# A scan that takes two chunks at a time, a convolution gate copied out of its PSUM bank, and an output panel asked for earlier

## The chip, the cores and the metric

The kernel runs as one program on the 8 cores of a Trainium2 chip. The cores do not talk to each other; each computes one eighth of the tokens with all of the weights. The time is device microseconds of the slowest core. Cores 0 to 3 are one die, cores 4 to 7 the other. On each core five engines have an instruction queue of their own and work through it strictly in order: PE (matmul), DVE (vector), ACT (scalar), POOL, and SP (here only transfers). They meet at semaphores. PE writes its results to PSUM, eight banks of 128 partitions by 512 floats; the kernel names them `ps0` to `ps7`.

## The reference, cut to what matters

One layer: a SwiGLU block, a mixer, a second SwiGLU block. Only the mixer is touched. With `h` the normed input:

```python
q, k, v, g, lr_f, lr_b, cb, cc, ch = split(h @ w_in)
# head group A: gated linear attention, forward and backward
o = scan(q, k, v, decay_f, s0_f) + flip(scan(flip(q), flip(k), flip(v), flip(decay_b), s0_b))
o_gla = rmsnorm(o) * gla_norm * silu(g)          # 4 heads
# head group B: short gated convolution
u = cc * ch
o_conv = cb * (w[0] * u[t-1] + w[1] * u[t] + w[2] * u[t+1])
mix = concat(o_gla, o_conv) @ w_out
```

The scan is done in chunks of 128 tokens. A chunk's output is the sum of a state part (q against the state before the chunk, one per direction) and a local part (the masked scores q k of the chunk against v).

## The kernel before, in words

A core holds 2048 tokens as 4 blocks (`blk`) of 512 columns; a block is 4 chunks. Every engine's order is the order in which the Python code records operations: there is no scheduler. A `Tile` carries the dependencies; a PSUM bank is one tile, so whoever writes any part of a bank waits for the last reader of any other part.

The mixer goes in this order. `chain(0, ...)` runs the state recurrence of heads 0 and 1 over all chunks (POOL, DVE and ACT work on 128x128 states). `core(0, ...)`, called **scan pass 0** here so that it is not taken for a core of the chip, produces these heads' outputs chunk by chunk. Then `chain(1)` and `core(1)` (**scan pass 1**) do the same for heads 2 and 3. In all four, `filler(n)` puts independent work between the steps. Its list holds 72 **units** of eight 128x512 matmuls each, in fixed order: 16 gate units (`g_unit`), 48 convolution units (`conv_unit`: for 4 channel groups j, 4 blocks, 3 parts), and the 8 output units of block 2 (`wout_unit(2, d)`). A rate of 1.25 means that five units go to four calls. `keep` units are held back for the end.

In a scan pass (line 1118) the loop takes one chunk a turn: `filler`; `scores(c + 1)`, four matmuls with 64 contracted rows into banks 4 and 5, followed by one DVE product with the mask into `at0` or `at1`; `pv_state(c)`, four matmuls with 64 rows into banks 6 and 7; `pv_local(c)`, four matmuls with 128 rows into the same banks, which read the masked scores. After the last chunk of a block `onorm_a` reads banks 6 and 7: a Square on ACT and a DVE product for each of two heads. One turn later, behind that turn's units, `onorm_b` does for both heads a matmul with ones, then Ln and Exp on ACT, then a product on POOL (in the last block of pass 1 on DVE) that makes the gated output `sg` which the output units read.

A convolution triple is parts 0, 1, 2 of one (j, blk). Part 0's bank is copied to `cu` by ACT at once. After part 1, `make_u` multiplies `cu` by the bank (DVE), scales the result by the middle tap (ACT Identity), and two tiny POOL instructions set row edges. `taps` is recorded one unit after part 2: two DVE multiply-adds for the outer taps, then a DVE product with part 2's bank, the gate. That last product reads the bank itself, so the bank stays taken until then. Units and `onorm_b` matmuls share banks 0 to 3 in a ring (`rbank`): each takes the bank used four allocations ago.

`load_wo(i)` issues the transfer of output panel i (512 KB, two output units each) from POOL's queue. Panels 2 and 3 are issued together behind the last convolution unit.

Of the kernel before, what the change touches and what calls it, by code (L numbers as in the profile page):

```python
# [13 lines left out]
NB = 4  # L14
# [141 lines left out]
def build_program():  # L156
# [28 lines left out]
    with es:  # L185
# [782 lines left out]
        def conv_unit(j, blk, part):  # L968
# [9 lines left out]
            pb = ps[:, b, :].rearrange("p (r t) -> p r t", t=64)  # L978

            def make_u():  # L980
                tt("dve", up[:, :, 1:65], cu3, pb, ALU.mult, [t_cu, t_ps[b]], [t_up])
                act(cu3, up[:, :, 1:65], AF.Identity, [t_up, t_vec], [t_cu], scale=vcol(CW + 4 + j))
                ts("pool", u4[:, :, 1:4, 0], u4[:, :, 0:3, 64], vcol(FL + 1), None, ALU.mult, None, [t_up, t_vec], [t_up])
                ts("pool", u4[:, :, 0:3, 65], u4[:, :, 1:4, 1], vcol(FL + 1), None, ALU.mult, None, [t_up, t_vec], [t_up])

            def taps():
                stt(cu3, up[:, :, 0:64], vcol(CW + j), cu3, ALU.mult, ALU.add, [t_up, t_cu, t_vec], [t_cu])
                stt(cu3, up[:, :, 2:66], vcol(CW + 8 + j), cu3, ALU.mult, ALU.add, [t_up, t_cu, t_vec], [t_cu])
                t_cm[(j, blk)] = P.alloc("cm%d_%d" % (j, blk), cm_off(j, blk), KB)
                tt("dve", bf(cm_off(j, blk), 512), cu, ps[:, b, :], ALU.mult, [t_cu, t_ps[b]], [t_cm[(j, blk)]])  # L990

            if part == 0:
                act(cu, ps[:, b, :], AF.Copy, [t_ps[b]], [t_cu])
# [4 lines left out]
            if part == 2 and blk == NB - 1:  # L998
# [8 lines left out]
                elif j == 3:  # L1007
                    load_wo(2)
                    load_wo(3)
# [108 lines left out]
        def core(p, rates, keep=8):  # L1118
            deferred = []

            def scores(c):
                blk, cc = c // 4, c % 4
                o = (c % 2) * 256
                for dr in range(2):
                    for hh in range(2):
                        b = 4 + hh
                        mm(ps[:, b, o + dr * 128:o + (dr + 1) * 128], kview(p, dr, blk)[hh * 64:(hh + 1) * 64, cc * 128:(cc + 1) * 128],
                           qview(p, dr, blk)[hh * 64:(hh + 1) * 64, cc * 128:(cc + 1) * 128], True, True,
                           [t_k[p][blk], t_q[p][blk]], [t_ps[b]])
                tt("dve", atv(c).rearrange("p (h f) -> p h f", f=256), ps[:, 4:6, o:o + 256],  # L1130
                   maskFB[:].rearrange("p (o f) -> p o f", o=1).to_broadcast([128, 2, 256]), ALU.mult,
                   [t_ps[4], t_ps[5], t_mask], [t_at[c % 2]])

            def pv_state(c):
                blk, cc = c // 4, c % 4
                for dr in range(2):
                    for hh in range(2):
                        mm(ps[:, 6 + hh, cc * 128:(cc + 1) * 128], xpv(dr, c)[hh * 64:(hh + 1) * 64, :],
                           qview(p, dr, blk)[hh * 64:(hh + 1) * 64, cc * 128:(cc + 1) * 128], dr == 0, False,
                           [t_xp[(dr, c)], t_q[p][blk]], [t_ps[6 + hh]])  # L1140

            def pv_local(c):
                cc = c % 4
                for hh in range(2):
                    vv = vview(c)[:, (2 * p + hh) * 128:(2 * p + hh + 1) * 128]
                    for dr in range(2):
                        mm(ps[:, 6 + hh, cc * 128:(cc + 1) * 128], vv, atv(c)[:, hh * 256 + dr * 128:hh * 256 + (dr + 1) * 128],
                           False, dr == 1, [t_vt[c], t_at[c % 2]], [t_ps[6 + hh]])

# [13 lines left out]

            def onorm_b(blk, st):
                bs = []
                for hh in range(2):
                    b = rbank()
                    bs.append(b)
                    mm(ps[:, b, :], onesB[:], st[hh][2], True, True, [t_ones, st[hh][3]], [t_ps[b]])
                rs = []  # L1170
                for hh in range(2):
                    r = f32(O_RS + hh * 2 * KB, 512)
                    t_r = P.alloc("rs%d" % hh, O_RS + hh * 2 * KB, 2 * KB)
                    act(r, ps[:, bs[hh], :], AF.Ln, [t_ps[bs[hh]]], [t_r], scale=1.0 / 128, bias=EPS)
                    act(r, r, AF.Exp, [t_r], [t_r], scale=-0.5)
                    rs.append((r, t_r))
                for hh in range(2):
                    o, t_o = st[hh][0], st[hh][1]
                    r, t_r = rs[hh]
                    hg = p * 2 + hh  # L1180
                    t_s = t_sg[(hg, blk)]
                    tt("dve" if p == 1 and blk == 3 else "pool", sgv(hg, blk), o, r, ALU.mult, [t_o, t_r], [t_s])
                    t_mix[(hg, blk)] = t_s

            scores(0)
            for c in range(16):
                filler(rates[c // 4], keep if c < 13 else min(keep, 5))
                while deferred and deferred[0][0] <= c:
                    onorm_b(*deferred.pop(0)[1])

                if c + 1 < 16:
                    scores(c + 1)
                pv_state(c)
                pv_local(c)
                if c % 4 == 3:
                    deferred.append((c + 1, onorm_a(c // 4)))
            return deferred, onorm_b

# [7 lines left out]
        dfr, ob = core(0, [1.25, 1.25, 1.25, 1.25])  # L1206
        chain_first = []
        filler(1.0)
        for _, a in dfr:
            ob(*a)  # L1210
        chain(1, 1.0)
        dfr, ob = core(1, [1.3, 1.3, 1.3, 1.3])
        assert len(fill) <= 8, len(fill)
        while len(fill) > 4:
            fill.pop(0)()
            unit_done()
        for _, a in dfr:
            ob(*a)
        while fill:
# [230 lines left out]
```

How the kernel before makes its waits and increments, by code:

```python
def emit_engine(prog, eng, handle, sems):  # L126
    waited = {}
    for op in prog.ops:
        if op.eng != eng:
            continue
        need = {}
        for d in op.deps:
            if d.sem is None:
                continue
            if d.eng == "pe" and eng == "pe" and not d.dma:
                continue
            if d.val > need.get(d.sem, 0):
                need[d.sem] = d.val
        for k, v in need.items():
            if v > waited.get(k, 0):
                handle.wait_ge(sems[k], v)
                waited[k] = v
        ins = op.fn(handle)
        if op.signal:
            ins.then_inc(sems[op.sem], 16 if op.dma else 1)
# [1212 lines left out]
            @block.sync  # L1358
            def _(h):
                emit_engine(P, "sp", h, sems)
                for k in out_keys:
                    h.wait_ge(sems[("dma", k)], 16 * P.dma_counts[k])
```

## Time and profile before

| what | value |
|---|---|
| three runs | 1278.35, 1280.44 (median), 1469.43 us |
| profiled execution, its own time | 1285.47 us |
| its span on the slowest core (core 1) | 1283.9 us |
| spans of the other cores | 1274.2 (core 5) to 1282.8 us (core 0) |
| PE busy on core 1 | 1232.8 us, 96% of the span |
| DVE, ACT, POOL busy | 592.7, 388.3, 177.8 us |
| chain of waits: PE's share | 89% |
| mixer's scan, both chains and passes | about 592 to 747 us of the span |

The profile is of one execution. A row of its time line gives the start, the length, the engine, the line of the kernel, the operation, output and inputs, their shape, the count of instructions merged in it, and in brackets how long the engine stood idle before it and what ended that. All matmuls have line 240, all activations 253, because helpers record them, so rows are told apart by shape and by inputs. `sb_arena` is the one large buffer in on-chip memory; nearly every operand lies in it. The granted clock is TensorE's, as a share of full speed.

### The profile page before, as it was taken

Reading aid. Unit: us, or ns where it says so; the run is one execution under the profiler, and the core shown is the slowest. Engines: PE = TensorE matmul, PEld = TensorE weight load, DVE = VectorE, ACT = ScalarE, POOL = GpSimd, SP = SyncE. Lnnn points to the kernel's source line nnn. Section 1 sums busy time; section 2 is a strip of 40 time slices with the busy share of each in tenths; the row PEclk is TensorE's granted clock in tenths of the full one; section 3 lists DMA queues with packets and bytes.
Section 4 is the critical chain, followed back from the end, with each engine's and each line's share of the span. In section 5 each row is a group of like instructions: output and inputs, shape, how many; then the busy total and the mean of one; then the engine's idle time right before and its main releaser. Section 6 shows DMA issues by size and latency. Waiting matters only on the chain.

```text
span 1283.9 us, 18529 instructions; the slowest of 8 cores (1274.2 to 1283.9 us)
## 1 busy us (share of the span) xinstructions
PE 1232.8 (96%) x6248; PEld 560.5 (44%) x6248; DVE 592.7 (46%) x944; ACT 388.3 (30%) x638; POOL 177.8 (14%) x282
## 2 busy tenths in 40 slices
PE   3899999999999999999999999999999999999996
PEld 0344444444444444444444444444444444444444
DVE  3233158255562355866577766311242122432566
ACT  5244100111001335677444445411101111001353
POOL 3112000100001000523344413201001000000000
PEclk9899999999999999999999999899999999999998
DMA  9994735757437110021414226605204221030113
GB/s 207 170 233 97 117 100 168 127 149 210 101 98 118 66 66 1 2 33 30 72 30 114 45 77 100 99 1 93 40 1 66 33 34 33 1 50 1 66 66 132
DMA packets 38684, 104.12 MB, mean 81 GB/s; under 512 B 4416, under 2 KB 11072, under 8 KB 36416
## 3 DMA queue, kind: packets, MB, share of 16 engines
q0 software_dynamic: 19008, 53.72, 25.4%
q1 hardware_dynamic: 19584, 49.23, 11.8%
q8 instruction: 52, 0.85, 0.3%
q14 instruction: 40, 0.33, 0.1%
HBM read 137.76 MB, written 14.68 MB: 119 GB/s over the span
## 4 chain that ended last, share of the span: by engine, by line
PE 89%; DVE 4%; DMA 3%; issue 2%; ACT 1%; POOL 1%; DVEq 0%; ACTq 0%; POOLq 0%
PE ps L240 89%; DMA sb_arena<-w_ada 3%; DVE sb_arena L268 2%; DVE sb_arena L257 1%; ACT sb_arena L253 1%; POOL sb_arena L237 1%; DVE sb_arena L872 0%; PE ps L244 0%; POOL sb_arena L264 0%; DVEq L141 0%; ACT L253 0%; POOL sb_arena L262 0%; DVEq L1341 0%; ACTq L141 0%; DVE sb_modT L257 0%
## 5 line engine op out<-in xcount | busy, mean ns | idle before, releaser
L240 PE MATMUL ps<-sb_arena 128*128 128x512 bf16 (+5 forms) x5840 | 1187.8, 367 | 18.2 <-ACT sb_arena L253 7.5
L240 PEld LDWEIGHTS ps<-sb_arena 128*128 128x128 bf16 (+3 forms) x5840 | 536.0, 98 | 664.7 <-issue 90.2
L253 ACT ACTIVATE sb_arena<-ps 128x512 f32<-128x512 f32 (+3 forms) x281 | 166.1, 599 | 681.3 <-PE ps L240 612.9
L257 DVE TENSOR_TENSOR sb_arena<-sb_arena,ps 128x512 bf16<-128x512 f32 (+1 forms) x208 | 142.9, 687 | 432.6 <-PE ps L240 388.1
L268 DVE SCALAR_TENSOR_TENSOR sb_arena<-ps,sb_der,sb_arena 128x512 f32<-128x512 f32 (+1 forms) x200 | 145.1, 728 | 110.9 <-PE ps L240 110.9
L253 ACT ACTIVATE sb_arena<-sb_arena 128x512 f32<-128x512 f32 (+3 forms) x194 | 124.2, 661 | 88.4 <-DVE sb_arena L268 72.2
L237 POOL DMA_DIRECT2D sb_arena<-w_ffn x88 | 47.0, 545 | 596.3 <-PE ps L240 445.6
L257 DVE TENSOR_TENSOR sb_arena<-sb_arena 128x512 f32<-128x512 f32 (+1 forms) x126 | 83.2, 695 | 43.2 <-ACT sb_arena L253 42.5
L264 POOL TENSOR_SCALAR sb_arena<-sb_arena,sb_der,sb_modT 128x512 bf16<-128x512 f32 x48 | 50.7, 1059 | 245.8 <-DVE sb_arena L257 225.3
L268 DVE SCALAR_TENSOR_TENSOR sb_arena<-sb_arena,sb_vec 128x512 f32<-128x512 f32 (+1 forms) x72 | 53.2, 759 | 12.5 <-POOL sb_arena L262 7.6
L640 DVE SCALAR_TENSOR_TENSOR sb_arena<-sb_arena 128x1024 f32<-128x1024 f32 x48 | 58.4, 1216 | 0.0
L240 PE MATMUL ps<-sb_arena,sb_onesB 128*128 128x512 bf16 (+1 forms) x124 | 35.9, 401 | 17.5 <-ACT sb_arena L253 16.6
L253 ACT ACTIVATE sb_arena<-sb_arena,sb_modT,sb_der 128x512 bf16<-128x512 f32 x40 | 32.1, 812 | 63.6 <-DVE sb_arena L257 40.8
L253 ACT ACT_TABLE_LOAD x24 | 30.8, 1283 | 18.2 <-PE ps L240 14.8
L268 DVE SCALAR_TENSOR_TENSOR sb_arena<-ps,sb_modT,sb_arena 128x512 f32<-128x512 f32 x32 | 23.9, 748 | 15.9 <-PE ps L240 15.5
L257 DVE TENSOR_TENSOR sb_arena<-ps,sb_mask 128x512 bf16<-128x512 f32 x32 | 21.9, 686 | 19.4 <-PE ps L240 19.3
L240 PEld LDWEIGHTS ps<-sb_arena,sb_onesB 128*128 128x128 bf16 x124 | 12.4, 100 | 37.6 <-issue 29.9
L872 DVE TENSOR_TENSOR_SCAN sb_arena<-sb_rmask,sb_arena 128x512 f32<-128x512 bf16 x16 | 19.6, 1241 | 9.8 <-ACT sb_arena L253 9.0
L257 POOL TENSOR_TENSOR sb_arena<-sb_arena 128x512 bf16<-128x512 f32 x14 | 21.7, 1568 | 9.3 <-ACT sb_arena L253 4.1
L262 POOL TENSOR_SCALAR sb_arena<-sb_arena,sb_ea 128x128 f32<-128x128 f32 x32 | 20.2, 643 | 18.6 <-ACT sb_arena L253 9.7
L253 ACT ACTIVATE sb_arena<-sb_arena,sb_vec 128x512 f32<-128x512 f32 x16 | 11.6, 722 | 36.1 <-DVE sb_arena L257 36.1
L268 DVE SCALAR_TENSOR_TENSOR sb_arena<-sb_arena,sb_eaF,ps 128x128 f32<-128x128 f32 x60 | 17.6, 343 | 4.7 <-ACT sb_arena L253 4.7
(46 smaller groups left out, 155.1 us busy)
## 6 DMA issues: line engine op xcount, KB each, us to landing
sb_arena<-w_adaT SPq DMA_DIRECT2D x48, 512.0 KB, 3.6
sb_arena<-w_ffn POOLq DMA_DIRECT2D x44, 512.0 KB, 9.4
sb_arena<-w_ffn POOLq DMA_DIRECT2D x44, 256.0 KB, 10.7
sb_arena<-w_ada POOLq DMA_DIRECT2D x12, 512.0 KB, 33.0
y<-sb_arena SPq DMA_DIRECT2D x24, 256.0 KB, 2.4
sb_arena<-x POOLq DMA_DIRECT2D x4, 1024.0 KB, 11.8
sb_arena<-x SPq DMA_DIRECT2D x4, 1024.0 KB, 16.8
xspill<-sb_arena SPq DMA_DIRECT2D x4, 1024.0 KB, 3.9
```

The costliest lines, as they stand in the source:

```text
L237: return P.add(q, lambda e: e.dma_start(out=out, in_=in_), reads=flat(reads), writes=flat(writes), dma_key=key)
L240: return P.add("pe", lambda e: e.matmul(out, lhsT, rhs, start=start, stop=stop), reads=flat(reads), writes=flat(writes))
L253: return P.add("act", lambda e: e.activation(out=out, in_=in_, func=func, **kw), reads=flat(reads), writes=flat(writes))
L257: return P.add(eng, lambda e: e.tensor_tensor(out=out, in0=in0, in1=in1, op=op), reads=flat(reads), writes=flat(writes))
L262: return P.add(eng, lambda e: e.tensor_scalar(out=out, in0=in0, scalar1=s1, scalar2=None, op0=op0), reads=flat(reads), writes=flat(writes))
L264: return P.add(eng, lambda e: e.tensor_scalar(out=out, in0=in0, scalar1=s1, scalar2=s2, op0=op0, op1=op1), reads=flat(reads), writes=flat( ...
L268: return P.add("dve", lambda e: e.scalar_tensor_tensor(out=out, in0=in0, scalar=scalar, in1=in1, op0=op0, op1=op1), reads=flat(reads), wri ...
L640: P.add("dve", lambda e: e.scalar_tensor_tensor(out=f32(SPARE + 8 * KB, 1024), in0=f32(off, 1024), scalar=1.0, in1=f32(SQ, 1024), op0=ALU. ...
L872: P.add("dve", (lambda u=u, c_=c_: lambda e: e.tensor_tensor_scan(out=c_, data0=rmask[:], data1=u, initial=0.0, op0=ALU.mult, op1=ALU.add))(),
```

## The change

1. In a scan pass the loop takes two chunks a turn. `scores` no longer includes the mask product; `mask` is its own function. A turn is: one filler call, one head's `onorm_b`, a second filler call, the other head's `onorm_b`; then the scores of two chunks, the state parts of two, the local parts of two, and then the two mask products of the next pair. The flag that clears a bank's accumulation stands on the first chunk of a pair only.
2. Pass 1's rate falls from 1.3 to 1.0 per call.
3. Part 2 of a convolution triple is copied out of its bank by ACT into a buffer `cgate`, and the last product of `taps` reads the copy.
4. `load_wo(2)` is issued after part 0 of the last triple rather than after part 2.

```diff
+            gate = f32(O_CT + 2 * CVB, 512)
+            if part == 2:
+                t_gate = P.alloc("cgate", O_CT + 2 * CVB, 2 * KB)
+                act(gate, ps[:, b, :], AF.Copy, [t_ps[b]], [t_gate])
...
-                tt("dve", bf(cm_off(j, blk), 512), cu, ps[:, b, :], ALU.mult, [t_cu, t_ps[b]], [t_cm[(j, blk)]])
-
+                tt("dve", bf(cm_off(j, blk), 512), cu, gate, ALU.mult, [t_cu, t_gate], [t_cm[(j, blk)]])
+
+            if (part, j, blk) == (0, 3, NB - 1):
+                load_wo(2)
...
                 elif j == 3:
-                    load_wo(2)
                     load_wo(3)
...
-            def onorm_b(blk, st):
+            def onorm_b(blk, st, hh):
+                b = rbank()
+                mm(ps[:, b, :], onesB[:], st[hh][2], True, True, [t_ones, st[hh][3]], [t_ps[b]])
...
+                act(r, ps[:, b, :], AF.Ln, [t_ps[b]], [t_r], scale=1.0 / 128, bias=EPS)
+                act(r, r, AF.Exp, [t_r], [t_r], scale=-0.5)
...
+            for c in range(0, 16, 2):
                 for hh in range(2):
...
+                    filler(rates[c // 4], keep if c < 14 else min(keep, 5))
+                    if held:
+                        onorm_b(*held, hh)
+                held = None
+                if c < 14:
+                    scores(c + 2)
+                    scores(c + 3)
                 pv_state(c)
+                pv_state(c + 1)
                 pv_local(c)
-                if c % 4 == 3:
-                    deferred.append((c + 1, onorm_a(c // 4)))
-            return deferred, onorm_b
+                pv_local(c + 1)
+                if c < 14:
+                    mask(c + 2)
+                    mask(c + 3)
+                if c % 4 == 2:
+                    held = onorm_a(c // 4)
+            return held, onorm_b
...
-        dfr, ob = core(1, [1.3, 1.3, 1.3, 1.3])
+        dfr, ob = core(1, [1.0, 1.0, 1.0, 1.0])
```

PE at the start of scan pass 1, before: the 128x512 rows are units, the 128x128 rows the small matmuls of the scan (4 for the first scores, then 12 a chunk).

```order
L240 MATMUL ps<-sb_arena 128x512 x56
L240 MATMUL ps<-sb_arena 128x128 x4
L240 MATMUL ps<-sb_arena 128x512 x8
L240 MATMUL ps<-sb_arena 128x128 x12
L240 MATMUL ps<-sb_arena 128x512 x8
```

The same place in the changed kernel, up to the first norm matmuls (`sb_onesB`).

```order
L240 MATMUL ps<-sb_arena 128x512 x56
L240 MATMUL ps<-sb_arena 128x128 x8
L240 MATMUL ps<-sb_arena 128x512 x16
L240 MATMUL ps<-sb_arena 128x128 x24
L240 MATMUL ps<-sb_arena 128x512 x16
L240 MATMUL ps<-sb_arena 128x128 x24
L240 MATMUL ps<-sb_arena 128x512 x8
L240 MATMUL ps<-sb_arena,sb_onesB 128x512
L240 MATMUL ps<-sb_arena 128x512 x8
L240 MATMUL ps<-sb_arena,sb_onesB 128x512
L240 MATMUL ps<-sb_arena 128x128 x24
```

Two units now stand together, 24 small matmuls follow them, and the two norm matmuls, which stood side by side, have a unit between them.

POOL at the end of scan pass 1, as one piece of the difference: the 128x2x3 instructions are the row edges of `make_u`, the 128x512 products the ends of `onorm_b`.

```order
-L262 TENSOR_SCALAR sb_arena<-sb_arena,sb_vec 128x2x3 x4
+L262 TENSOR_SCALAR sb_arena<-sb_arena,sb_vec 128x2x3 x2
 L257 TENSOR_TENSOR sb_arena<-sb_arena 128x512 x2
 L262 TENSOR_SCALAR sb_arena<-sb_arena,sb_vec 128x2x3 x2
-L237 DMA sb_arena<-w_out 128x2048 x2
-L257 TENSOR_TENSOR sb_arena<-sb_arena 128x512 x2
+L237 DMA sb_arena<-w_out 128x2048
+L257 TENSOR_TENSOR sb_arena<-sb_arena 128x512
+L262 TENSOR_SCALAR sb_arena<-sb_arena,sb_vec 128x2x3 x2
+L257 TENSOR_TENSOR sb_arena<-sb_arena 128x512
+L237 DMA sb_arena<-w_out 128x2048
```

The product of the second head now stands behind the row edges of a `make_u`, and the last panel's transfer behind that product.

## Rows read from the trace of the kernel before

**Rows 1.** Core 1: stretch, length, busy (count) of PE, PEld, DVE, ACT, POOL, clock, DMA.
```profile
592.00:747.00 155.00, 148.11 (x1064) 69.37 (x1063) 101.75 (x180) 74.54 (x158) 61.15 (x98) 0.99 0.32 67
612.00:665.00 53.00, 50.06 (x397) 23.82 (x395) 32.46 (x49) 22.36 (x38) 16.63 (x29) 1.00 0.37 57
694.00:747.00 53.00, 49.05 (x353) 22.58 (x352) 37.08 (x51) 19.38 (x35) 16.66 (x23) 0.97 0.35 86
```
**Rows 2.** Core 5: the same stretch of the mixer.
```profile
590.00:745.00 155.00, 146.99 (x1060) 68.95 (x1059) 102.49 (x181) 75.53 (x160) 61.15 (x98) 1.00 0.33 73
```
**Rows 3.** Core 1, PE's time line in the scan: four of its idle stretches.
```profile
638.98 10.77 PE L240 MATMUL ps<-sb_arena 128*128 128x512 bf16 x76 [1.71 <-DVE sb_arena L257]
...
654.90 8.27 PE L240 MATMUL ps<-sb_arena 128*128 128x512 bf16 x52 [0.74 <-DVE sb_arena L257]
...
732.22 0.86 PE L240 MATMUL ps<-sb_arena,sb_onesB 128*128 128x512 bf16 x2 [0.73 <-ACT sb_arena L253]
...
743.66 2.11 PE L240 MATMUL ps<-sb_arena 128*128 128x128 bf16 x12 [0.72 <-DVE sb_arena L257]
```
**Rows 4.** Core 5, PE's time line at the end of scan pass 1.
```profile
733.84 5.37 PE L240 MATMUL ps<-sb_arena 128*128 128x512 bf16 x45 [1.30 <-POOL sb_arena L257]
```
**Rows 5.** Core 1, stretches with a lower granted clock; columns as in Rows 1.
```profile
734.50:737.80 3.30, 3.21 (x9) 1.03 (x8) 2.82 (x3) 0.69 (x2) 2.66 (x2) 0.50 1.03 169
...
750.00:766.00 16.00, 16.00 (x63) 6.62 (x62) 9.37 (x15) 9.16 (x15) 2.35 (x3) 0.82 0.09 36
```
**Rows 6.** Core 1, PE's time line: norm matmuls before small and before large ones; large ones.
```profile
624.21 0.59 PE L240 MATMUL ps<-sb_arena,sb_onesB 128*128 128x512 bf16 x2
624.74 11.36 PE L240 MATMUL ps<-sb_arena 64*128 64x128 bf16 x88
...
745.61 0.59 PE L240 MATMUL ps<-sb_arena,sb_onesB 128*128 128x512 bf16 x2
746.04 9.70 PE L240 MATMUL ps<-sb_arena 128*128 128x512 bf16 x40
...
774.65 13.98 PE L240 MATMUL ps<-sb_arena 128*128 128x512 bf16 x64
```
**Rows 7.** Core 1, groups by shape, 612 to 747 us: busy, mean ns, idle before.
```profile
L268 DVE SCALAR_TENSOR_TENSOR sb_arena<-sb_arena,sb_vec 128x512 f32<-128x512 f32 x32 | 29.1, 909 | 10.4 <-POOL sb_arena L262 7.6 <-ACT sb_arena L253 1.1
L257 DVE TENSOR_TENSOR sb_arena<-ps,sb_mask 128x512 bf16<-128x512 f32 x32 | 21.9, 686 | 19.4 <-PE ps L240 19.3
...
L253 ACT ACTIVATE sb_arena<-ps 128x512 f32<-128x512 f32 x31 | 18.2, 591 | 21.3 <-PE ps L240 21.2
L253 ACT ACTIVATE sb_arena<-sb_arena,sb_vec 128x512 f32<-128x512 f32 x16 | 11.6, 722 | 36.1 <-DVE sb_arena L257 36.1
L268 DVE SCALAR_TENSOR_TENSOR sb_arena<-ps,sb_vec,sb_arena 128x512 f32<-128x512 f32 x16 | 11.3, 744 | 4.0 <-ACT sb_arena L253 3.9
```
**Rows 8.** Core 1, groups by shape, whole span: a DVE product without PSUM.
```profile
L257 DVE TENSOR_TENSOR sb_arena<-sb_arena 128x512 bf16<-128x512 f32 x30 | 20.9, 697 | 10.9 <-ACT sb_arena L253 10.9
```
**Rows 9.** Core 1, time line of DVE and POOL: two triples' taps and a block's POOL products.
```profile
628.24 2.56 DVE L268 SCALAR_TENSOR_TENSOR sb_arena<-sb_arena,sb_vec 128x512 f32<-128x512 f32 x2
628.98 2.94 POOL L257 TENSOR_TENSOR sb_arena<-sb_arena 128x512 bf16<-128x512 f32 x2 [1.79 <-ACT sb_arena L253]
630.90 0.69 DVE L257 TENSOR_TENSOR sb_arena<-sb_arena,ps 128x512 bf16<-128x512 f32 x1
...
636.45 1.59 DVE L268 SCALAR_TENSOR_TENSOR sb_arena<-sb_arena,sb_vec 128x512 f32<-128x512 f32 x2
```
**Rows 10.** Core 1, time line: Ln, Exp and POOL products at the end of pass 1.
```profile
732.75 0.60 ACT L253 ACTIVATE sb_arena<-ps 128x512 f32<-128x512 f32 x1 [0.18 <-PE ps L240]
733.44 0.63 ACT L253 ACTIVATE sb_arena<-sb_arena 128x512 f32<-128x512 f32 x1
...
734.22 2.94 POOL L257 TENSOR_TENSOR sb_arena<-sb_arena 128x512 bf16<-128x512 f32 x2 [1.53 <-ACT sb_arena L253]
```
**Rows 11.** Core 1, transfers issued from 600 to 760 us: size, median us to landing.
```profile
sb_arena<-w_out POOLq DMA_DIRECT2D x4, 512.0 KB, 8.5
```

More of the change, by code:

```diff
@@ L1118, in core @@
         def core(p, rates, keep=8):
-            deferred = []
             def scores(c):
@@ L1129, in scores, with mask @@
                            [t_k[p][blk], t_q[p][blk]], [t_ps[b]])
+            def mask(c):
+                o = (c % 2) * 256
                 tt("dve", atv(c).rearrange("p (h f) -> p h f", f=256), ps[:, 4:6, o:o + 256],
@@ L1138, in pv_state @@
                         mm(ps[:, 6 + hh, cc * 128:(cc + 1) * 128], xpv(dr, c)[hh * 64:(hh + 1) * 64, :],
-                           qview(p, dr, blk)[hh * 64:(hh + 1) * 64, cc * 128:(cc + 1) * 128], dr == 0, False,
+                           qview(p, dr, blk)[hh * 64:(hh + 1) * 64, cc * 128:(cc + 1) * 128], dr == 0 and c % 2 == 0, False,
                            [t_xp[(dr, c)], t_q[p][blk]], [t_ps[6 + hh]])
@@ L1147, in pv_local @@
                         mm(ps[:, 6 + hh, cc * 128:(cc + 1) * 128], vv, atv(c)[:, hh * 256 + dr * 128:hh * 256 + (dr + 1) * 128],
-                           False, dr == 1, [t_vt[c], t_at[c % 2]], [t_ps[6 + hh]])
+                           False, dr == 1 and c % 2 == 1, [t_vt[c], t_at[c % 2]], [t_ps[6 + hh]])
             def onorm_a(blk):
@@ L1162, in onorm_a @@
                 return blk, st
-            def onorm_b(blk, st):
-                bs = []
-                for hh in range(2):
[L1167 to L1192, printed above, removed]
+            def onorm_b(blk, st, hh):
+                b = rbank()
+                mm(ps[:, b, :], onesB[:], st[hh][2], True, True, [t_ones, st[hh][3]], [t_ps[b]])
+                r = f32(O_RS + hh * 2 * KB, 512)
+                t_r = P.alloc("rs%d" % hh, O_RS + hh * 2 * KB, 2 * KB)
+                act(r, ps[:, b, :], AF.Ln, [t_ps[b]], [t_r], scale=1.0 / 128, bias=EPS)
+                act(r, r, AF.Exp, [t_r], [t_r], scale=-0.5)
+                hg = p * 2 + hh
+                t_s = t_sg[(hg, blk)]
+                tt("dve" if p == 1 and blk == 3 else "pool", sgv(hg, blk), st[hh][0], r, ALU.mult, [st[hh][1], t_r], [t_s])
+                t_mix[(hg, blk)] = t_s
@@ L1193, in core @@
+            for c in range(2):
+                scores(c)
+            for c in range(2):
+                mask(c)
+            held = None
+            for c in range(0, 16, 2):
+                for hh in range(2):
+                    filler(rates[c // 4], keep if c < 14 else min(keep, 5))
+                    if held:
+                        onorm_b(*held, hh)
+                held = None
+                if c < 14:
+                    scores(c + 2)
+                    scores(c + 3)
                 pv_state(c)
+                pv_state(c + 1)
@@ L1206, in build_program @@
         dfr, ob = core(0, [1.25, 1.25, 1.25, 1.25])
-        chain_first = []
         filler(1.0)
-        for _, a in dfr:
-            ob(*a)
+        for hh in range(2):
+            ob(*dfr, hh)
         chain(1, 1.0)
-        dfr, ob = core(1, [1.3, 1.3, 1.3, 1.3])
+        dfr, ob = core(1, [1.0, 1.0, 1.0, 1.0])
         assert len(fill) <= 8, len(fill)
@@ L1216, in build_program @@
             unit_done()
-        for _, a in dfr:
-            ob(*a)
+        for hh in range(2):
+            ob(*dfr, hh)
         while fill:
```

## The prediction, made before the changed kernel ran

> **What bounds the kernel now.** I first took PE's share: it is busy for 96% of the span and holds 89% of the chain of waits, so only what lets PE stand still, or makes a matmul longer, costs time. Then the stretch of the mixer in which the changed code runs: in 155 us of core 1 PE is busy 148.11, so 6.9 us are idle [rows 1]; on core 5 it is 8.0 us [rows 2]. The change cannot give back more idle time than that, 0.6% of the kernel. Next, PE's time line there. The waits are 1.71 and 0.74 us for a DVE product with a PSUM operand (a unit whose bank still belongs to an unfinished `taps`), 0.73 for ACT (the norm matmul waits for its Square), 0.72 for the last mask product [rows 3], and on core 5 1.30 for the POOL product that the first output unit reads [rows 4]. 2.9 and 4.0 us of the idle time lie in the two passes, so the chain between them has none [rows 1]. Last the clock: from 734.5 to 737.8 us core 1 runs at 0.50, its lower level of 1.2 GHz, just after PE stood idle at 732; later stretches go at 0.82 [rows 5]. Core 5's 1.30 us wait falls into what is the slow stretch on core 1, so core 1 pays for the same product with clock.
>
> **What goes.** *Idle time.* Four causes are removed. The copied gate frees part 2's bank about 0.6 us after the unit (ACT copy 591 ns [rows 7]) and no longer waits for two taps. Masks are recorded two units before they are read, the last pair's too. The scan's banks 6 and 7 are rewritten two units after `onorm_a`, not one. So all 6.9 us go, and are charged anew below where a wait returns. *Clock.* 3.3 us at 0.50 lose 1.65 us if PE no longer stands idle before them. *Shape changes.* Two norm matmuls take 0.53 us up to the next start when 64-row matmuls follow (624.21 to 624.74) and 0.43 when 128-row ones do (745.61 to 746.04) [rows 6], so a change of the contracted rows costs 0.10 us. I price the way back, from state part to local part, alike (an estimate). Before, a pass changes 34 times: two for the first scores, two for each of 16 chunks. Now 2 + 8 x 2 = 18. Twice 16 fewer, at 0.10, is 3.2 us; if only the way in costs, 1.6.
>
> **What is added.** *Sixteen gate copies* on ACT, 16 x 0.591 = 9.5 us; ACT is busy 74.5 of 155 us [rows 1] and PE waits for none of them, so nothing, unless an ACT instruction that PE waits for stands behind one. *The last product* now has both inputs in on-chip memory: 697 ns [rows 8] against 690 with a PSUM input [rows 9], nothing by itself. Beside a POOL product it may cost more. Two taps take 1.59 us alone, but 2.56 when they meet POOL's product, while the product with a PSUM operand right after them took its 0.69 with POOL still busy [rows 9]. The new product is shaped like the taps, so its bound is 0 to 0.97 us each time it meets one; that is DVE time, not yet PE time. Over the passes the taps average 909 ns [rows 7], 0.32 us a triple above 1.50, which is one blocked triple in three. So I take half of the bound where a walk below comes near POOL.
>
> The Trainium skill says this outright (SBUF — State Buffer, Who interferes with whom): a DVE instruction with two SBUF inputs contends with a GpSimd instruction that reads SBUF, and the one that comes second is blocked fully. By that rule the norm waits below would be 1.2 us each, not 0.7, and the total 1 us higher; if the product stayed at the 0.69 of the row with PSUM, they would be 0.2 and the total 1 us lower.
>
> *Fewer units in pass 1.* 16 calls at 1.0 against 20.8 move units behind the pass. The matmuls are the same, and three output units then run where nothing of the scan is waited for: zero.
>
> *New wait 1: the norm matmul.* It stands one unit behind the pair. Its Square waits in ACT's queue behind the Identity of the preceding `make_u` when that unit was a part 1, which the unit order makes so once per pass. From the end of the pair before, DVE has 0.3 us of signal (a norm matmul of 0.22 starts at 732.22 [rows 3], its Ln at 732.75 [rows 10]), two masks 1.37, taps 2.56, last product 0.70 to 1.67, `make_u` 0.69: 5.6 to 6.6. Identity 0.72 and Square 0.59 make it 6.9 to 7.9 [rows 7 to 9]. PE is there after two units of 1.75 (13.98 / 8 [rows 6]), 24 small matmuls and one more unit. A run of 52 matmuls in 8.27 us [rows 3] with four units leaves 1.28 for 20 small ones, so 24 take 1.5: 6.75 in all. It waits 0.2 to 1.2; I take 0.7, twice, 1.4 us (0 to 2.4).
>
> *New wait 2: the first output unit.* It reads both gated outputs of block 2, the second head's last. That head's Ln is now queued behind a whole unit, and on ACT behind that unit's Identity. From the end of the pair (10, 11): signal 0.3, masks 1.37, two norm products 1.49, taps 1.59 to 2.56, last product 0.70, `make_u` 0.69, Identity 0.72, Ln and Exp up to POOL's start 1.47 (732.75 to 734.22), one POOL product 1.47 (half of 2.94): 9.8 to 10.8 [rows 7 to 10]. PE needs it after two units, two norm matmuls 0.44, small ones 1.5, a third unit and seven of eight matmuls: 3.5 + 0.44 + 1.5 + 1.75 + 1.5 = 8.7. It waits 1.1 to 2.1. I take 2.1, with blocked taps, because the first head's POOL product of this block starts while they run; core 5's 1.30 is what the same read costs now [rows 4].
>
> *The panel.* Panel 3 is issued on POOL behind that product. From there to the seventh output unit PE has 0.2 + a pair's state and local parts 0.8 + five units 8.75 + norm matmuls 0.44 = 10.2 us; a transfer lands in 8.5 [rows 11]. Hidden by 1.7 us. Panel 2 now leaves before that product and lands long ahead of the fifth output unit, 6.7 us after it; issued where it was, it would come 1.8 us late. So the move is worth nothing against the kernel before, and keeps a new wait out. On POOL it puts a 0.6 us issue ahead of the first head's product, which nothing waits for first.
>
> **Sum.** -6.9 - 1.65 - 3.2 + 1.4 + 2.1 = -8.2 us. The profiled execution took 1285.47 us, 5.0 above the median of the runs, 1280.44. That gives 1277.2 for a like execution, and 1272.2 against the median. Since a 2.1 us wait remains at the place where core 1's clock fell, I count half of the 1.65 back: **1273 us**.
>
> **Rivals.**
> - *Nothing new is late* (chance 0.12). POOL and taps miss one another and both new waits vanish: 3.5 us less, 1269.5. For it: two triples in three met no POOL product before. Against: the second walk is late by 1.1 us even with free taps.
> - *The gain is spent* (0.12). Waits for the late chain taps, `make_u`, Identity come up in most blocks instead of one per pass: 6 blocks x 1.2 in place of 1.4, the clock falls again: 5.8 + 0.8 more, 1279.6, no change. For it: the four engines hand the same data round in strict order, and I put a Square and an Ln behind an Identity that waits. Against: three turns in four have the norm matmul's Square ahead of it.
> - *Slower: DVE becomes the bound of the passes* (0.05). A pair takes PE 3.5 + 1.5 = 5.0 us; DVE has masks 1.37, a norm product 0.74 and two thirds of a triple (taps 1.59, product 0.70, `make_u` 0.69), 4.1. It turns slower where DVE needs 5.75 a pair, since 16 x 0.73 = 11.7 is all that goes. If taps and product are blocked in every triple (2.56 + 1.67 for 2.29) it is 5.4; its waits in order, 0.5 a triple for POOL's edges, 0.25 a norm product for the Square [rows 7] and 0.3 for the pair's end, bring 6.3. Then each pair is 1.3 us late: +20.8 - 11.7 = +9, 1289. Against: POOL has two products per four units, so not every triple can meet one; DVE is busy 32.5 and 37.1 of 53 us in the passes now [rows 1].
> - *Slower by clock* (0.02). Stretches of 0.82 already follow the mixer [rows 5]; a scan without gaps could pull them forward over its 155 us: 148 x (1 / 0.82 - 1) = +32, so 1305. Against: the passes with gaps of under 2 us ran at 1.00 [rows 1]. The Trainium skill (TensorE: Matmul & The Clock Gate, Seeing it yourself) has a limiter that takes a die to 13/16 once three of its cores run dense matmuls and holds it while the load lasts; these rows show dense matmuls on all cores at 1.00, so it does not hold here as stated.
> - The forecast itself: 0.69.
>
> **Range and chances.** Low: both new waits zero and the shape change right gives 1269; the lowest run lies 2 below the median, so 1267. High: the spent gain, 1279.6, plus 1.4 for one more 0.82 stretch of half the length: 1281. That leaves out the slower rivals (0.07) and about as much below and above. A measurement of this kernel cannot tell much under 2% (25.6 us) from no change. All cases but the clock rival lie within that: faster 0.01 (no row holds so much), within 0.97, slower 0.02.
>
> **What the changed profile would show.** PE's idle time over the mixer falls from 6.9 to about 3.5 us and the waits for DVE products with PSUM operands vanish. An idle stretch of 0.3 to 1.2 before a single norm matmul, released by ACT, once per pass; one of about 2 us in the first output unit, released by POOL. The mixer's stretch is 8 us shorter. No 0.50 clock between 600 and 740 us. A DVE product without PSUM of up to 1.67 us beside POOL. No wait for a panel. The prediction is wrong if PE waits for masks at the scores, if the state-to-local change was free, or if the chain puts more than 5 us of new idle time into the passes.

## The result, and the profile of the changed kernel

| | time |
|---|---|
| changed kernel, four runs | 1272.51 us median (1272.28 to 1273.22) |
| kernel before, beside it | 1278.35 and 1280.44 us (two disturbed runs, 1397.73 and 1469.43, are left out of the ratio) |
| ratio | 0.9947, 95% interval 0.9923 to 0.9971 |
| the same pair run again (first experiment) | 0.9934, 0.9918 to 0.9949 |

So the change makes the kernel 0.5 to 0.7% faster, 7 to 8 us. The forecast, 1273, lies on the measured median, but the reasons behind it are right only in part. And the prediction held that a change of this size cannot be told from none; the interval does tell it.

The first view is one stretch, from the first gate unit to the first output unit of block 3, on core 5, which is the slowest core in the profiled execution of the changed kernel. The columns are those of [rows 1]: stretch, length, busy time of PE, PEld, DVE, ACT, POOL, clock, DMA share, GB/s. Before:

```profile
583.40:749.20 165.80, 157.79 (x1121) 74.33 (x1120) 109.29 (x194) 82.50 (x171) 61.15 (x98) 1.00 0.32 71
```

After, and behind it two stretches at a lower clock:

```profile
583.10:742.60 159.50, 154.43 (x1122) 75.55 (x1121) 113.29 (x194) 89.16 (x187) 59.98 (x98) 0.99 0.33 74
...
727.90:731.30 3.40, 3.40 (x13) 1.41 (x11) 3.12 (x6) 1.09 (x2) 0.00 (x0) 0.50 1.02 172
740.50:755.80 15.30, 15.30 (x60) 6.38 (x59) 9.15 (x14) 8.33 (x14) 3.05 (x3) 0.81 0.01 2
```

The stretch is 6.3 us shorter. Length less busy gives PE's idle time: 8.0 us before, 5.1 after, so 2.9 came from there. 3.4 came from busy time, although 3.4 us at 0.50 add 1.7 to it that core 5 did not have before. On core 1 the two stretches are 166.7 and 159.3 us, 7.4 shorter; there both kernels have such a slow stretch (for before, [rows 5]).

PE's time line after, core 5: the idle stretches, which answer to [rows 3, 4].

```profile
644.09 0.38 PE L240 MATMUL ps<-sb_arena,sb_onesB 128*128 128x512 bf16 x1 [1.13 <-ACT sb_arena L253]
...
707.85 0.38 PE L240 MATMUL ps<-sb_arena,sb_onesB 128*128 128x512 bf16 x1 [1.18 <-ACT sb_arena L253]
...
715.16 2.90 PE L240 MATMUL ps<-sb_arena 64*128 64x128 bf16 x32 [0.43 <-DVE sb_arena L257]
...
726.90 3.53 PE L240 MATMUL ps<-sb_arena 128*128 128x512 bf16 x22 [2.34 <-POOL sb_arena L257]
```

No unit waits for its bank any more. The norm matmul waits for its Square once per pass (1.13, 1.18), the scores of the seventh pair wait for a mask (0.43), the first output unit for the second head's POOL product (2.34). This is the chain that ends in the last of them, in the time line of DVE, ACT, POOL and PE:

```profile
716.29 1.29 DVE L257 TENSOR_TENSOR sb_arena<-ps,sb_mask 128x512 bf16<-128x512 f32 x2 [0.68 <-PE ps L240]
...
717.92 1.41 DVE L268 SCALAR_TENSOR_TENSOR sb_arena<-ps,sb_vec,sb_arena 128x512 f32<-128x512 f32 x2 [0.34 <-ACT sb_arena L253]
...
719.25 2.69 DVE L268 SCALAR_TENSOR_TENSOR sb_arena<-sb_arena,sb_vec 128x512 f32<-128x512 f32 x2
...
720.12 1.26 POOL L257 TENSOR_TENSOR sb_arena<-sb_arena 128x512 bf16<-128x512 f32 x1 [0.79 <-ACT sb_arena L253]
722.04 0.69 DVE L257 TENSOR_TENSOR sb_arena<-sb_arena 128x512 bf16<-128x512 f32 x1
722.65 0.68 DVE L257 TENSOR_TENSOR sb_arena<-sb_arena,ps 128x512 f32<-128x512 f32 x1
...
723.42 0.72 ACT L253 ACTIVATE sb_arena<-sb_arena,sb_vec 128x512 f32<-128x512 f32 x1 [3.45 <-DVE sb_arena L257]
724.05 0.58 ACT L253 ACTIVATE sb_arena<-ps 128x512 f32<-128x512 f32 x1
...
724.72 0.63 ACT L253 ACTIVATE sb_arena<-sb_arena 128x512 f32<-128x512 f32 x1
...
725.50 1.26 POOL L257 TENSOR_TENSOR sb_arena<-sb_arena 128x512 bf16<-128x512 f32 x1
...
726.90 0.38 PE L240 MATMUL ps<-sb_arena 128*128 128x512 bf16 x1 [2.34 <-POOL sb_arena L257]
```

Two masks, the two products of `onorm_a`, two taps, the last product and `make_u` follow one another on DVE. ACT stood idle for 3.45 us until `make_u` had made what the Identity (723.42) needs, and behind that Identity stands the second head's Ln (724.05), then its Exp and its POOL product, for which PE waits. From the masks' start to the end of the POOL product it is 10.5 us. The second of the two taps is blocked beside POOL's product: 2.69 for the pair of taps against 1.59 alone [rows 9].

The groups by shape in that stretch, core 5 (busy, mean ns, idle before), the taps and DVE's products without PSUM:

```profile
L268 DVE SCALAR_TENSOR_TENSOR sb_arena<-sb_arena,sb_vec 128x512 f32<-128x512 f32 x32 | 30.4, 950 | 10.3 <-POOL sb_arena L262 4.6 <-ACT sb_arena L253 4.0
L257 DVE TENSOR_TENSOR sb_arena<-sb_arena 128x512 bf16<-128x512 f32 x18 | 16.5, 918 | 4.4 <-DVE sb_arena L268 2.5 <-ACT sb_arena L253 1.8
```

Sixteen of the 18 are last products, which took 690 ns each with the gate in PSUM [rows 9]. Five of the 18 take 1.22 to 1.78 us, the others 0.69.

### The profile page after: what moved, and what is told of

It reads as the page before. It is cut to its first block, busy times and chain, and to the rows that moved or that the text cites. A ratio compares the mean times of both kernels' runs of the same rounds, so it can differ in the third digit from the quotient of the medians.

```text
span 1270.7 us, 18546 instructions; the slowest of 8 cores (1261.9 to 1270.7 us)
## 1 busy us (share of the span) xinstructions
PE 1222.1 (96%) x6248; PEld 560.1 (44%) x6248; DVE 596.8 (47%) x944; ACT 395.2 (31%) x654; POOL 176.6 (14%) x282
## 4 chain that ended last, share of the span: by engine, by line
PE 91%; DVE 3%; DMA 2%; issue 1%; ACT 1%; POOL 1%; DVEq 0%; ACTq 0%; POOLq 0%
PE ps L240 91%; DMA sb_arena<-w_ada 2%; DVE sb_arena L268 1%; ACT sb_arena L253 1%; DVE sb_arena L257 1%; POOL sb_arena L237 0%; DVE sb_arena L872 0%; PE ps L244 0%; POOL sb_arena L264 0%; ACT L253 0%; POOL sb_arena L257 0%; DVEq L141 0%; DVE sb_modT L257 0%; POOL sb_arena L262 0%; DVE sb_der L268 0%
## 5 line engine op out<-in xcount | busy, mean ns | idle before, releaser
L253 ACT ACTIVATE sb_arena<-ps 128x512 f32<-128x512 f32 (+3 forms) x297 | 174.1, 598 | 658.3 <-PE ps L240 591.0
L257 DVE TENSOR_TENSOR sb_arena<-sb_arena,ps 128x512 bf16<-128x512 f32 (+1 forms) x192 | 132.0, 687 | 419.1 <-PE ps L240 375.7
L257 DVE TENSOR_TENSOR sb_arena<-sb_arena 128x512 f32<-128x512 f32 (+1 forms) x142 | 98.5, 725 | 45.2 <-ACT sb_arena L253 41.9
L253 ACT ACTIVATE sb_arena<-sb_arena,sb_vec 128x512 f32<-128x512 f32 x16 | 11.5, 722 | 41.5 <-DVE sb_arena L257 41.5
```

The source lines that it names most:

```text
L253: return P.add("act", lambda e: e.activation(out=out, in_=in_, func=func, **kw), reads=flat(reads), writes=flat(writes))
L257: return P.add(eng, lambda e: e.tensor_tensor(out=out, in0=in0, in1=in1, op=op), reads=flat(reads), writes=flat(writes))
```

## The experiments

Every ratio is to the kernel before, run beside it on the same chip. The changed kernel again, the copy alone, pairs alone and the late Identity shared one chip; one chunk after another, the panel, the gated reloads and the products on DVE a second; the last three a third. Kernels on different chips are compared by their ratios.

**The changed kernel again.**

> The changed kernel again, as the mark for the kernels beside it. Theory: 0.9947 of the kernel before (0.9923 to 0.9971), 6.8 us; idle time of TensorE in the mixer 5.1 us, in four waits (1.13, 1.18, 0.43 and 2.34 us), against 6.8 to 8.0 before.

Measured: 1270.16 against 1278.28 us, ratio 0.9934 (0.9918 to 0.9949), with waits of 1.12, 1.17, 0.43 and 2.34 on core 5. The gain holds when it is run again.

**The gate copy alone**, on the kernel before.

```diff
+            gate = f32(O_CT + 2 * CVB, 512)
+            if part == 2:
+                act(gate, ps[:, b, :], AF.Copy, [t_ps[b]], [t_gate])
-                tt("dve", ..., cu, ps[:, b, :], ALU.mult, ...)
+                tt("dve", ..., cu, gate, ALU.mult, ...)
```

> Kernel before with the gate copy alone. Theory of the prediction (the copy only frees a bank): the three waits for a DVE product that reads the bank (1.71, 0.74 and 0.74 us) vanish and nothing comes in their place: 3.2 us faster, ratio 0.9975. Rival (the product, now with two operands in on-chip memory, is blocked beside POOL's product and delays what stands behind it on DVE by up to 0.97 us): products of over 1 us in the trace, new waits for masks or norm matmuls, under 1.5 us faster, ratio 0.999 to 1.001.

Measured: 1.000 (0.9991 to 1.001): worth nothing. Its stretch, core 5, has 9.2 us of idle time, not less than before:

```profile
585.90:752.60 166.70, 157.54 (x1121) 74.28 (x1120) 114.20 (x194) 89.93 (x187) 62.53 (x98) 1.00 0.33 71
```

Its time line shows why:

```profile
637.52 3.34 POOL L257 TENSOR_TENSOR sb_arena<-sb_arena 128x512 bf16<-128x512 f32 x2 [2.92 <-ACT sb_arena L253]
638.16 1.57 DVE L257 TENSOR_TENSOR sb_arena<-sb_arena 128x512 bf16<-128x512 f32 x1
639.65 0.68 DVE L257 TENSOR_TENSOR sb_arena<-ps,sb_mask 128x512 bf16<-128x512 f32 x1
...
640.48 1.81 PE L240 MATMUL ps<-sb_arena 64*128 64x128 bf16 x17 [1.82 <-DVE sb_arena L257]
```

The wait of 1.71 us for the bank [rows 3] is gone, and in its place the next scores wait 1.82 us for a mask that stands on DVE behind the last product. That product now takes 1.57 us beside POOL's, where it took 0.69 from PSUM. The rival holds, but not alone: the blocking makes 0.88 of the 1.82 us, and the other 0.94 (an estimate from these rows) would stand without it, since the mask comes after the taps and the product in DVE's order.

**Pairs alone**: the changed kernel without the copy.

> Changed kernel without the gate copy: the last product reads the bank again. Theory (copy and pairs add up): what the copy alone gives is lost, so some 3 us slower than the changed kernel, ratio to the kernel before 0.997, and waits for a DVE product return at units. Rival 1 (in pairs the taps stand behind two masks and come later, so the bank waits grow): over 5 us slower than the changed kernel, ratio 0.999 or more. Rival 2 (the copy is worth nothing once chunks go in pairs): within 1 us of the changed kernel.

Measured: 0.9932 (0.9919 to 0.9946), the second rival: the same as with the copy. Core 5:

```profile
583.90:742.50 158.60, 152.88 (x1122) 74.89 (x1121) 107.89 (x194) 82.60 (x171) 59.27 (x98) 1.00 0.36 74
```

Waits for the bank are back (1.11, 1.39, 1.39 and 1.49 the longest), 5.7 us idle in all, but no wait of 2.34, and the clock is at 1.00 throughout. Two of them, where norm matmuls take a bank of the same ring:

```profile
637.03 0.38 PE L240 MATMUL ps<-sb_arena,sb_onesB 128*128 128x512 bf16 x1 [1.39 <-DVE sb_arena L257]
...
724.30 0.38 PE L240 MATMUL ps<-sb_arena,sb_onesB 128*128 128x512 bf16 x1 [1.49 <-DVE sb_arena L257]
```

So the gain needs no copy. It belongs to the pairs, with what this kernel keeps of the change beside them: the lower rate of pass 1, which no run separates, and the earlier panel, which has a run below.

**One chunk after another inside the pair**: 32 more changes of the contracted rows, nothing else moved.

```diff
-                    scores(c + 3)
-                pv_state(c)
-                pv_state(c + 1)
-                pv_local(c)
-                pv_local(c + 1)
+                pv_state(c)
+                pv_local(c)
+                if c < 14:
+                    scores(c + 3)
+                pv_state(c + 1)
+                pv_local(c + 1)
```

> Changed kernel in which the pair's matmuls go chunk after chunk (scores, state, local; scores, state, local), so 32 more changes between 64 and 128 contracted rows, with the same units, masks and waits around them. Theory (0.10 us a change, both ways): 3.2 us slower than the changed kernel, ratio to the kernel before 0.996. Rival (only the way in to 64 rows costs): 1.6 us slower, 0.9947. Rival (the change of shape is hidden or free, and the gain of pairs is in the waits alone): 0.9934, as the changed kernel.

Measured: 0.993 (0.9917 to 0.9944), as the changed kernel. Its stretch and its idle rows, core 5:

```profile
583.60:741.50 157.90, 155.61 (x1122) 74.97 (x1121) 112.08 (x194) 89.68 (x187) 60.31 (x98) 1.00 0.34 75
```

```profile
645.08 0.38 PE L240 MATMUL ps<-sb_arena,sb_onesB 128*128 128x512 bf16 x1 [0.38 <-ACT sb_arena L253]
...
716.12 3.12 PE L240 MATMUL ps<-sb_arena 64*128 64x128 bf16 x32 [0.21 <-DVE sb_arena L257]
...
727.65 6.65 PE L240 MATMUL ps<-sb_arena 128*128 128x512 bf16 x41 [1.69 <-POOL sb_arena L257]
```

The price is real: the same 32 matmuls (one pair and one unit, at 716.12) take 3.12 us against 2.90 in the changed kernel, 0.11 for each of the two changes that came back there. Over the stretch PE is busy 2.7 us more than in pairs alone, also at full clock, 0.085 for each of 32. Yet idle time is 2.8 us less than in the changed kernel. The waits end when DVE, ACT and POOL are done; PE, coming later, waits less. Behind the shorter last wait no core falls to 0.50, either, which gives back another 1.7 us where the changed kernel lost it. The time is the one expected if the changes were free, and they are not: they cost about what was said, and in this kernel their saving is worth nothing. What it is worth in the kernels below, which have few waits left, was not tried.

**Late Identity.** In the changed kernel `make_u` keeps only its product. Its Identity and row edges are recorded with part 2, ahead of the gate copy, so they stand behind the Square, the Ln and the POOL product.

```diff
             if part == 2:
+                late_u.pop()()
...
                 tt("dve", up[:, :, 1:65], cu3, pb, ALU.mult, ...)
+            def rest_u():
                 act(cu3, up[:, :, 1:65], AF.Identity, ...)
                 ts("pool", ...)
```

> Changed kernel in which make_u keeps only its product; its Identity on ACT and its row edges on POOL are recorded with the triple's part 2, ahead of the gate copy. So no Square, Ln or POOL product stands behind an instruction that waits for the late make_u product. Theory (the new waits come from that order): the waits of 1.13 and 1.18 us before a norm matmul vanish, that of 2.34 at the first output unit falls to under 0.3, 4.5 us less idle time: 1268, ratio 0.991. Rival (the chain of DVE itself is late, and the waits move to the taps, the masks or the scores): idle time falls by under 2 us, 1271 to 1274. On the clock: if the stretch at 0.50 follows the wait of 2.34 us it vanishes, 1.7 us more (1266.5); if it stays, something else brings it.

Measured: 0.9909 (0.9893 to 0.9924), 1267.0 us, with 1.5 us of idle time on core 5 and the clock at 1.00:

```profile
584.50:738.30 153.80, 152.25 (x1122) 75.06 (x1121) 110.20 (x194) 90.92 (x187) 58.79 (x98) 1.00 0.34 77
```

All three waits are gone, and on core 5 so is the stretch at 0.50. The 0.43 for a mask stays, so that one does not come from the order of the Identity. The time is 3.2 us less, not 4.5 or more, since some cores wait anew. PE on core 0, and there the landing of the panel that it waits for (size, median us to landing):

```profile
737.68 7.03 PE L240 MATMUL ps<-sb_arena 128*128 128x512 bf16 x24 [1.98 <-DMA sb_arena<-w_out]
```

```profile
sb_arena<-w_out POOLq DMA_DIRECT2D x1, 512.0 KB, 11.5
```

**Panel 2 where it was**, in the changed kernel.

```diff
-            if (part, j, blk) == (0, 3, NB - 1):
-                load_wo(2)
...
                 elif j == 3:
+                    load_wo(2)
                     load_wo(3)
```

> Changed kernel with output panel 2 issued where it was, behind the last triple's part 2. Theory of the prediction: its transfer then stands behind the second head's POOL product and lands 1.8 us after the fifth output unit wants it: 1.8 us slower than the changed kernel, ratio 0.9948, with a wait for w_out in TensorE's time line. Rival (a panel lands in 6 us, as panel 3 did on core 5, and TensorE is late there anyway by the wait of 2.34 us and the slow clock): no wait, 0.9934.

Measured: 0.9972 (0.9961 to 0.9983), 4.9 us slower than the changed kernel's 0.9934. On most cores the late one is not panel 2 but panel 3, issued 0.6 us behind it. The wait is 0.28 us on core 5, 3.67 on core 2 and, on core 0:

```profile
744.94 3.57 PE L240 MATMUL ps<-sb_arena 128*128 128x512 bf16 x8 [3.31 <-DMA sb_arena<-w_out]
```

Core 4 is the exception. It alone kept its full clock behind the wait of 2.33 us, so it came to the fifth output unit earlier:

```profile
730.27 6.44 PE L240 MATMUL ps<-sb_arena 128*128 128x512 bf16 x40 [2.33 <-POOL sb_arena L257]
...
739.18 5.30 PE L240 MATMUL ps<-sb_arena 128*128 128x512 bf16 x16 [2.04 <-DVE sb_arena L257]
```

The second wait is put down to DVE, but panel 2, issued there at 730.07, landed 8.9 us later, at 738.97, so it may well be the panel's: the lateness that the prediction had for panel 2. (On core 6 the fifth unit waits 0.40 us, put down to the panel.) On core 0 the units took 8.06 us instead of 6.44, at the lower clock, and panel 2, landing at 737.6, was there by the 738.0 at which the fifth unit began.

**Late Identity, reloads behind panel 3.** Two reloads of x, 1 MB each, left SP's queue 0.35 us after that panel; here they wait until it has landed.

```diff
-                dma("sp", ..., xs_d[...], [t_spill[blk]], ...)
+                dma("sp", ..., xs_d[...], [t_spill[blk], woA[3][1]], ...)
```

> Identity and edges late, and the two reloads of x that started 0.35 us behind panel 3 now wait until that panel has landed. In the run without this, panel 3 took 11.3 to 11.5 us on cores 0 and 3 and TensorE waited for it 1.6 to 2.0 us; cores 1 and 5, where it took 8.9 to 9.2, did not wait. Theory (panel 3 shares the transfer engines with the reloads): it lands in 5 to 7 us, no core waits for it, the reloads are needed 20 us later and cost nothing: 1.5 to 2 us faster, ratio 0.9895. Rival (all eight cores fetch the panel at once and that is what slows it): it lands as late, 0.991; or the late reloads make the next stage wait, over 0.992.

Measured: 0.9895 (0.988 to 0.991), 1265.35 us; no core waits for a panel. The interval overlaps that of 0.9909, so the time alone does not tell the two apart; the landing does. Panel 3 on core 0, where it took 11.5:

```profile
sb_arena<-w_out POOLq DMA_DIRECT2D x1, 512.0 KB, 6.9
```

On the eight cores it is 5.0 to 7.5 us, against 8.4 to 11.5 without the gate.

Core 5's stretch has 1.2 us of idle time:

```profile
584.30:737.90 153.60, 152.42 (x1122) 75.14 (x1121) 108.90 (x195) 90.41 (x187) 59.39 (x98) 1.00 0.32 67
```

**The same with all products of `onorm_b` on DVE.**

```diff
-                tt("dve" if p == 1 and blk == 3 else "pool", sgv(hg, blk), ...)
+                tt("dve", sgv(hg, blk), ...)
```

> The kernel with late Identity, late edges and gated reloads, and all 16 products of onorm_b on DVE instead of POOL, so nothing on POOL reads beside the taps. Theory (DVE's operations with two on-chip operands are blocked beside POOL's product): no tap and no last product above 0.8 us (1.57 to 1.84 when blocked now), the wait of 0.43 us for a mask goes; but DVE stands in order behind each Exp. If that costs less than the blocking, 0.4 to 1 us faster than with POOL, ratio 0.989. Rival (DVE waiting for Exp delays masks and make_u): new waits at scores or state parts, 1 to 4 us slower, 0.9905 to 0.993.

Measured: 0.9905 (0.9892 to 0.9919), 1266.41 us; the intervals do not tell it from 0.9895. Taps and products, core 5:

```profile
L268 DVE SCALAR_TENSOR_TENSOR sb_arena<-sb_arena,sb_vec 128x512 f32<-128x512 f32 x32 | 24.0, 749 | 10.8 <-POOL sb_arena L262 7.2 <-ACT sb_arena L253 2.0
L257 DVE TENSOR_TENSOR sb_arena<-sb_arena 128x512 bf16<-128x512 f32 x32 | 21.7, 690 | 10.1 <-ACT sb_arena L253 7.6 <-DVE sb_arena L268 2.0
```

Without a product on POOL not one tap or product is stretched: 749 and 690 ns, against 950 and 918 in the changed kernel. So POOL's product is what stretches them. But DVE stands 7.6 us for ACT before these products, mostly for the Exps, PE waits 2.8 us (five waits of 0.24 to 0.82), and the time is no better.

**The copy in the best version**, the one with gated reloads and POOL's products, which was run again beside it.

```diff
-                act(gate, ps[:, b, :], AF.Copy, [t_ps[b]], [t_gate])
...
-                tt("dve", ..., cu, gate, ALU.mult, ...)
+                tt("dve", ..., cu, ps[:, b, :], ALU.mult, ...)
```

> The best kernel so far (pairs, late Identity and edges, gated reloads) without the gate copy. Theory (with a late Identity the taps come later, and only the copy keeps the units from waiting for them): waits of 1.1 to 1.5 us for a DVE product that reads the bank come back in three to five places, 3 to 5 us slower, ratio 0.992 to 0.9935. Rival (the copy is worth nothing here too: what the bank costs, the product blocked beside POOL's costs with the copy): 0.989 to 0.990, as with the copy.

> The best kernel so far beside the two others on one chip: 0.9895 of the kernel before (0.988 to 0.991), TensorE's idle time in the mixer 1.2 to 1.8 us on each core, no wait for a panel. If the ratio lies above 0.991, the earlier figure was the chip's.

Measured together: 1272.03 us (0.9952, 0.9938 to 0.9965) without the copy, 1265.41 (0.99, 0.9887 to 0.9914) with it. The second figure is the earlier one again; its waits from 583 to 750 us come to 1.1 to 2.2 us by core, a little wider than expected, and none is for a panel. Here the copy is worth 6.6 us. Without it, core 5:

```profile
631.02 4.72 PE L240 MATMUL ps<-sb_arena 128*128 128x512 bf16 x40 [1.99 <-DVE sb_arena L257]
```

This is the longest of seven waits, 7.9 us in all: late taps hold the banks, and only the copy lets them go.

**The late Identity alone**, the edit shown above made to the kernel before, so with one chunk a turn and no copy.

> Kernel before with nothing but the late Identity and late edges: one chunk a turn, no copy, panel as before. Theory (that order costs waits in pairs alone: before, both heads' Squares and Lns stand ahead of the Identity, except once): the wait of 0.73 us for ACT and of 1.30 at the first output unit fall, 1 to 2 us faster, ratio 0.9985 to 0.9992, and the waits for the bank and the masks stay, since they come from DVE. Rival (most of what the late order gave the pairs it gives single chunks too): 4 us faster or more, 0.997 or less. Rival (the taps now wait for the Identity, and the bank for the taps): slower, over 1.001.

Measured: 1.0021 (1.0012 to 1.003), slower, the second rival. The two longest waits, core 5, are for a bank and for a mask:

```profile
639.22 10.77 PE L240 MATMUL ps<-sb_arena 128*128 128x512 bf16 x76 [1.71 <-DVE sb_arena L257]
...
700.45 8.96 PE L240 MATMUL ps<-sb_arena 64*128 64x128 bf16 x68 [2.05 <-DVE sb_arena L257]
```

The 1.30 us at the output unit stayed as well. The order pays only with pairs and copy: pairs with the late Identity and no copy came to 0.9952, pairs alone to 0.9932.

## Where the prediction was right, and where it was wrong

The time came out because errors of both signs met, which is luck. Three steps failed. The sum let all 6.9 us of idle time go, the bank waits by the copy, and put what stands on DVE behind a blocked last product at nothing: the copy alone is worth nothing, and a wait of 1.82 us for a mask takes the place of the 1.71 for the bank. It added the saving of the shape changes and the new waits as terms of their own: with the shape changes back, the kernel is as fast. And it held that nothing under 2% can be told from no change, and gave that 0.97: the measured ratio, 0.9947, has an interval of 0.0024 to either side. By its steps:

**"All 6.9 us go."** The four waits did go, but the credit was wrong. The prediction gave the waits for a bank to the copy; alone, the copy moved the time by nothing, and the pairs gave all of the gain without it. The step that failed is that a last product blocked beside POOL "is DVE time, not yet PE time". One row shows it turn into PE time: the mask behind it, 0.88 of the 1.82 us that PE waits. The bound of 0.97 us a meeting held in that row; the longest product of the changed kernel, 1.78, is 1.09 over its 0.69. Taking half of the bound where a walk came near, and nothing for masks behind it, was not right. The page named there (the Trainium skill: SBUF — State Buffer, Who interferes with whom) says that two such instructions exclude each other, and the prediction drew from it a blocked last product and norm waits of 1.2 us. The trace agrees that they do (last products of 1.22 to 1.78 us beside POOL's), and the norm waits were 1.13 and 1.18, but not for that reason: in both walks the last product took its 0.69, and it was the taps that met POOL (DVE, core 5):

```profile
638.70 2.43 DVE L268 SCALAR_TENSOR_TENSOR sb_arena<-sb_arena,sb_vec 128x512 f32<-128x512 f32 x2 [0.76 <-POOL sb_arena L262]
641.30 0.69 DVE L257 TENSOR_TENSOR sb_arena<-sb_arena 128x512 bf16<-128x512 f32 x1 [0.17 <-DVE sb_arena L268]
...
701.54 3.34 DVE L268 SCALAR_TENSOR_TENSOR sb_arena<-sb_arena,sb_vec 128x512 f32<-128x512 f32 x2
705.06 0.69 DVE L257 TENSOR_TENSOR sb_arena<-sb_arena 128x512 bf16<-128x512 f32 x1 [0.17 <-DVE sb_arena L268]
```

**New waits.** Place, order and cause are shown by the late Identity, which removes all three. The sum had 3.5 us for them; they took 4.65. The walk to the output unit gave 9.8 to 10.8 us from the end of the pair, and the rows give 10.5 from the masks' start, which is where the pair's last small matmul ends (716.3): right. The walk to the norm matmul gave 6.9 to 7.9, and the second one measures 7.5 (700.34 to 707.85): right in length, with longer taps and a shorter product than put down. The mis-sized term is PE's side: 24 small matmuls were put at 1.5 us, scaled from single chunks. In pairs 32 matmuls take 2.90, a unit's 1.75 of them, which leaves 1.15 for 24. PE came earlier by 0.35, and the waits of 0.7 became 1.05, near what was measured. The 0.43 for a mask was not forecast at all; the prediction had named a wait for masks at the scores as a sign that it is wrong.

**Shape changes.** 3.2 us were forecast. The row shown gives 0.22 a pair, about 3.5 over 16 pairs, the sum of busy time 2.7. What the way in and the way back cost apart, no run here tells. But this term and the new waits were added as if they stood apart. They do not: chunk after chunk the kernel is as fast, since the waits shrink by 2.8 us. Time saved ahead of a wait that another engine ends only lengthens the wait.

**Clock.** Half of 1.65 us was counted as given back. In the changed kernel the stretch at 0.50 follows the wait of 2.34 us on cores 1, 2, 3, 5 and 7; nothing came back on the slowest core. In pairs alone, where that wait is gone, and one by one, where it is 1.7 us, no core's mixer fell to it; with the late Identity only core 0's did, behind its wait of 1.98 us for a panel. The rows named against the last rival show cores 1 and 5; in the profile of the kernel before, no core is below 0.93 in any 4 us from 640 to 728 us.

**What was missing.** PE's busy time fell by another 2.2 us (157.79 to 155.61 in the one-by-one kernel, which has as many shape changes as before). I read it as the part of short waits that the view counts as busy, since before there were ten waits in the time line and here three; no run tells this apart. So on core 5: 2.9 less idle, 2.7 for shape changes, 2.2 more, less 1.7 for the clock, is 6.1 of the 6.3 us. Which part of the new turn gives the gain (the early masks, the banks that are rewritten later, the norm matmuls set apart, the rate of pass 1) is open: only the copy and the shape changes are shown not to.

**The panel.** Nothing against the kernel before, and no panel is waited for: right. Issued where it was it would have cost 4.9 us, not 1.8, and mostly by panel 3. The prediction had each panel land in 8.5 us alone and left out the reloads of x; with these and panel 2 beside it, panel 3 is over 3 us late on core 0. The 1.8 us for panel 2 may be what core 4 shows, 2.04; on core 0 the lower clock hid it.

**Rivals and chances.** None of the rivals came true. That a measurement tells little under 2% was wrong: runs beside one another told 0.5% apart, with an interval of 0.24% to either side, and the whole forecast lay inside a band which it called no change. Of what the changed profile was to show, the waits came where they were said to; idle time fell to 5.1 us, not 3.5, and the clock did not stay up.

## What to carry to other kernels

Do not add a saving and a wait as separate terms: follow the saving to the next wait whose end another engine sets, and count only what is left behind it. In a queue that runs in order, record what waits for a late input (here the Identity and the edges) behind what the busiest engine waits for. A copy that frees a bank can be worth nothing while the work behind the bank is what is late, and 0.5% once that work is allowed to be late, so test such parts together with the order that needs them.

## What the runs showed of the hardware

- A DVE instruction with both operands in on-chip memory that started behind a POOL product ended about 0.55 us after it: taps from 719.25 end at 721.94, POOL's product at 721.38. With one operand in PSUM it kept its 0.69 us [rows 9].
- A 512 KB panel landed in 6.9 us on core 0 (5.0 to 7.5 on all) where the two 1 MB reloads were held back, and in 11.5 (8.4 to 11.5) where they followed it by 0.35 us.
- A stretch at 0.50 was seen behind waits of 0.73 [rows 3, 5] to 3.31 us, not on every core, and not behind each such wait: core 5 before stood idle for 1.30 us [rows 4] and kept its clock, core 2 with panel 2 where it was for 3.67, and three of eight cores of the changed kernel for 2.34. What decides that is open.
- The stretches at 0.81 and 0.82 [rows 5] came again in the changed kernel's first profile (15.3 us on core 5, and again from 788 us), and in none of the eleven later ones, on three chips. They are not the change's.
